# Retention products of a hybrid decoder layer, spread over all 96 attention halves in place of the first 80

## The diff under test

A round has six halves in place of five, with the 32 matmuls of a tile cut 5, 5, 6, 5, 5, 6. The 16 rounds then cover halves 0 to 95. The loops of all engines go on to index 104, behind the last attention half, for what is left of the last tiles' retention. In a round the second reading of the tile's queries moves from half 3 to half 4 and its combination from half 4 to half 5; all else keeps its place in the round.

```diff
     NH = 2 * NB
-    R = 5
-    part = (0, 6, 13, 19, 26, 32)
+    R = 6
+    part = (0, 5, 10, 16, 21, 26, 32)
+    HE = 17 * R + 3
...
     def sp_second(e):
-        for H in range(NH + 1):
+        for H in range(HE):
             i, r = divmod(H, R)
             if H % 2 == 0:
                 values_in(H // 2 + 2)
-            if H % 2 == 0 and H:
+            if H % 2 == 0 and 0 < H <= NH:
                 block_done(H // 2 - 1)
...
     def pe_second(e):
-        for H in range(NH + 1):
+        for H in range(HE):
             i, r = divmod(H, R)
             if H < NH:
                 score(*divmod(H, 2))
             if own(i):
                 for u, lo, hi in chunks(i, r):
                     pe_product(e, u, lo, hi)
-            if H:
+            if 0 < H <= NH:
                 value(*divmod(H - 1, 2))
...
     def act_second(e):
-        for H in range(NH):
+        for H in range(HE):
             i, r = divmod(H, R)
-            exps(*divmod(H, 2))
+            if H < NH:
+                exps(*divmod(H, 2))
...
     def dve_second(e):
-        for H in range(NH + 1):
+        for H in range(HE):
...
-            if r == 3 and own(i):
+            if r == 4 and own(i):
                 dve_read(e, ("qr", P_OWN + i))
-            if H % 2 == 0 and H:
+            if H % 2 == 0 and 0 < H <= NH:
                 out(H // 2 - 1)
...
     def pool_second(e):
-        for H in range(NH + 1):
+        for H in range(HE):
...
-            if r == 4 and own(i):
+            if r == 5 and own(i):
                 pool_combine(e, ("qr", P_OWN + i))
...
-            if H >= 66 and H % 2 == 0:
+            if H % 2 == 0 and 66 <= H <= NH:
                 n = H // 2 - 33
```

## The computation

```python
q_a, k_a, v_a, q_r, k_r, v_r, g_r = in_projection(x, w_in)
o_att = mix_dilations([dilated_branch_prompt(q_a, k_a, v_a, w, d, rel_bias)
                       for w, d in ((128, 1), (512, 4), (2048, 16))])
o_ret, state = retention_prompt(rotary(q_r, pos), rotary(k_r, pos) * DK_RET ** -0.5, v_r)
y_ret = retention_output(o_ret, g_r)
y = layer_output(x, o_att, y_ret, w_out, ...)
# retention of one chunk of 128 tokens, per head
scores = (q @ k.T) * decay
o = scores @ v + (q @ state) * q_decay
state = gamma ** 128 * state + k_dec.T @ v
```

## Baseline

| what | before |
|---|---|
| median of 3 runs | 1312.72 us (1304.49 to 1320.94) |
| the profiled execution | 1305.73 us |
| its span on the slowest core | 1304.2 us |
| TensorE busy | 1072.6 us (82%) |
| VectorE busy | 563.0 us (43%) |
| ScalarE busy | 369.9 us (28%) |
| GpSimd busy | 583.2 us (45%) |
| mean granted TensorE clock, slowest core | 0.916 |

### One profiled run, no edit

The page is one execution under the profiler, slowest core; times in us unless marked ns, Lnnn a source line. Parts: engine busy times, 40 slices in busy tenths (PEclk is TensorE's granted clock), DMA queues, the critical chain, the costliest instruction groups (busy, mean ns, idle before and its releaser), DMA issues.

```text
span 1304.2 us, 22599 instructions; the slowest of 8 cores (1288.2 to 1304.2 us)
## 1 busy us (share of the span) xinstructions
PE 1072.6 (82%) x6998; PEld 542.7 (42%) x6998; DVE 563.0 (43%) x1394; ACT 369.9 (28%) x567; POOL 583.2 (45%) x704
## 2 busy tenths in 40 slices
PE   2687889999339999887534299998999899989995
PEld 1344546434215555544411144444444444444442
DVE  0132324223646788887647500486027702760022
ACT  0122222322004656665512223021321132213200
POOL 5374756553003344357611166232763277326722
PEclk9798999999669999999566699998999999999998
DMA  9889854875235667565579978122872178106401
GB/s 149 129 125 156 150 107 89 184 185 139 80 79 151 162 154 163 125 182 151 178 190 196 226 129 139 42 82 81 138 137 97 66 138 152 56 32 121 84 33 49
DMA packets 98587, 163.89 MB, mean 126 GB/s; under 512 B 11836, under 2 KB 54076, under 8 KB 97448
## 3 DMA queue, kind: packets, MB, share of 16 engines
q0 software_dynamic: 31952, 74.24, 35.4%
q1 hardware_dynamic: 64208, 79.79, 21.5%
q10 hardware_dynamic: 2312, 8.41, 1.6%
HBM read 196.74 MB, written 39.88 MB: 181 GB/s over the span
## 4 chain that ended last, share of the span: by engine, by line
PE 67%; DMA 10%; DVE 9%; issue 5%; POOL 4%; ACT 3%; SPq 1%; POOLq 1%; DVEq 0%; ACTq 0%
PE pp L1605 18%; PE pp L1632 17%; PE pp L571 13%; PE pp L547 5%; PE pp L1578 4%; DMA arenaZ<-GS 2%; DMA arenaX<-w_in 2%; PE pp L1244 2%; ACT arenaX L1321 1%; DMA arenaY<-c_cs 1%; PE pp L1621 1%; DMA vp<-arenaY 1%; DVE arenaX L1378 1%; POOL arenaX L849 1%; POOL gT L877 1%
## 5 line engine op out<-in xcount | busy, mean ns | idle before, releaser
L571 PE MATMUL pp<-arenaX,arenaY 128*128 128x512 bf16 (+2 forms) x1080 | 255.2, 384 | 17.8 <-DMA arenaX<-w_in 10.3
L1605 PE MATMUL pp<-arenaY 128*128 128x512 bf16 x1024 | 234.4, 388 | 13.1 <-ACT arenaY L1688 13.1
L1632 PE MATMUL pp<-arenaX,arenaY 128*128 128x512 bf16 x1024 | 223.1, 379 | 2.2 <-POOL arenaY L1856 2.2
L1856 POOL TENSOR_TENSOR arenaY<-arenaY 128x512 bf16<-128x512 f32 x128 | 132.7, 1037 | 99.9 <-ACT arenaY L1705 99.8
L571 PEld LDWEIGHTS pp<-arenaX,arenaY 128*128 128x128 bf16 x1080 | 100.9, 101 | 136.7 <-issue 47.4
L1605 PEld LDWEIGHTS pp<-arenaY 128*128 128x128 bf16 x1024 | 99.3, 99 | 132.1 <-issue 23.8
L1632 PEld LDWEIGHTS pp<-arenaX,arenaY 128*128 128x128 bf16 x1024 | 99.6, 98 | 121.2 <-issue 3.1
L1321 ACT ACTIVATE arenaX<-pp,negm 128x1024 bf16<-128x1024 f32 x96 | 107.1, 1116 | 135.4 <-PE pp L1244 125.2
L835 POOL TENSOR_TENSOR arenaY<-arenaY 128x256 bf16<-128x256 f32 (+4 forms) x76 | 47.1, 620 | 200.4 <-DVE arenaY L752 200.1
L1705 ACT ACTIVATE arenaY<-pp 128x512 f32<-128x512 f32 x128 | 76.4, 597 | 163.7 <-PE pp L1605 123.4
L1378 DVE TENSOR_TENSOR arenaX<-arenaX,arenaY 128x1024 bf16<-128x1024 bf16 x96 | 86.1, 897 | 57.2 <-ACT arenaX L1321 53.7
(11 more groups left out here) (195 smaller groups left out, 1492.0 us busy)
## 6 DMA issues: line engine op xcount, KB each, us to landing
arenaY<-w_up POOLq DMA_DIRECT2D x64, 512.0 KB, 5.8
arenaY<-xt POOLq DMA_DIRECT2D x49, 256.0 KB, 7.0
arenaX<-VV SPq DMA_DIRECT2D x69, 130.0 KB, 3.5
arenaY<-OB SPq DMA_DIRECT2D x32, 260.0 KB, 3.1
arenaX<-w_down POOLq DMA_DIRECT2D x8, 1024.0 KB, 16.0
arenaX<-w_in POOLq DMA_DIRECT2D x28, 256.0 KB, 16.5
arenaX<-xt POOLq DMA_DIRECT2D x26, 256.0 KB, 6.2
arenaZ<-xo SPq DMA_DIRECT2D x11, 512.0 KB, 4.1
```

The lines of the kernel that those rows point to most:

```text
L571: ins = e.matmul(out[:, c0:512], lhsT=x_t[:, c, :], rhs=wj[j][:, c, c0:512], start=c == 0, stop=c == 7)
L1605: ins = e.matmul(ps[use % 4], lhsT=wup[rk % 4][:, k % 2, c, :], rhs=x1T[:, c, :], start=c == 0, stop=c == 7)
L1632: ins = e.matmul(ps[use % 4], lhsT=hT[:, c, t * 128:(t + 1) * 128], rhs=wdn[:, c, half * 512:(half + 1) * 512], start=c == 0, stop=c == 31)
L1856: e.tensor_tensor(out=hT[:, k, :], in0=relu_t[hk % 2], in1=relu_t[hk % 2], op=ALU.mult).then_inc(s_hT, 1)
```

## On the chip

About level: a run takes 0.47% more time than it did.

The changed kernel is slower by half a per cent. Its median is 1321.35 us, that of the kernel before 1315.56 us, over 20 runs each; the ratio is 1.0047 with a 95% interval of 1.0026 to 1.0068, or about 6.2 us. The profiled executions have spans of 1312.6 us (after) and 1304.2 us (before) on their slowest cores, which are two different cores. (Executions in which the cores of one die ran at a lower clock are left out of all ratios.)

The account below looks back on a forecast made before the run. The prediction took TensorE to set the attention's pace while products run beside it. 22 us saved, less 9 for the tail and 3 for late rounds, gave 10 us less: 1303 us, between 1290 and 1317 us.

Parts of the forecast that it names:

- thin end: Attention's last 16 halves, without products, 614.25 to 651.67 us; from half 85 each takes about 2.1 us; the change removes it.
- TensorE sets the pace, so one more half costs 0.6 to 1.1 us in a round: Attention rounds: 16 sixth halves add 14 us where 36.3 us go, so the last exponential starts some 22 us earlier.
- Late rounds: GpSimd is busy 18.3 of 23 us and may stretch a round of six, 3 us off: Late attention rounds: GpSimd's load may lengthen rounds of six, so 3 us are taken off the gain.
- The tail costs 9 us: Behind the last attention block: the last tile's retention, 15 us plus 3 us store, where 9.2 us go today.
- The output stage only moves with it: Output stage: it starts behind a 32.5 us load that only moves with the attention's end, so the gain passes through.
- a round is bound by its waits, 1319 us: Attention rounds: waits bind, not TensorE; sixth halves cost 34 us against 36.3 saved, plus 9 us tail; no own chance given.
- the ring: Attention halves without products: score, exponential and weighting wait for each other, about 2.1 us a half from half 85 on.

## Looking back

### Why the prediction was wrong

**Main cause.** The kernel became 6.2 us slower (ratio 1.0047) because the longer rounds cost nearly as much as the thin end that they replaced, and a tail was added: by the medians over the eight cores, the attention got 4.5 us shorter and what follows it up to the output stage's first load 9.7 us longer. The largest avoidable part of the rounds' cost is an order on GpSimd: from half 66 on, the normalisation of an attention block stands ahead of the query combination in every round, and key reading, weighting and TensorE's products wait behind it. With only that order turned round, the changed kernel took 0.9952 of the time before, 12.5 us less. The same edit in the unchanged kernel, whose rounds of five meet that order only every second time, gave 4.2 us.

**"TensorE sets the pace, so one more half costs 0.6 to 1.1 us in a round": this step failed.** 16 sixth halves were to cost 14 us, with 3 us allowed for late rounds, against 36.3 us saved. On the slowest cores the 96 halves take 264.37 us after the change where the first 80 took 228.5 us before (385.71 to 614.25): 35.8 us for 16 more halves (32.0 by the medians over the eight cores). The last exponential starts 0.5 us earlier, counted from the first (4.5 us by the medians), and not 19 us. Of the 35.8 us, 3.4 are in the first round; the rest, but for a few tenths, falls in three places:

- In the ten rounds before half 66, a round takes 15.13 us with TensorE busy 13.66 (a tenth of 151.34 and 136.56). The window of the kernel before over its twelve rounds from half 5 to 65 reads

```profile
404.70:566.74 162.04, 151.10 (x1630) 87.76 (x1629) 132.71 (x268) 99.54 (x119) 67.08 (x81) 1.00 0.64 152
```

  which is 13.50 us and 12.59 busy for a round. TensorE's own work grew by 1.07 us, at the top of the estimate; the round grew by 1.63 us, 16.3 us in all. An engine that is busy 93% of a round still has seams, and the new half brought one of its own. What makes up this 0.56 us is not settled: with the transposes moved a half later the rounds did not get shorter.
- Two rounds that ran before half 65 now run behind it, where the stored branches are added and a round was longer already, 15.84 us against 13.50: 4.7 us that the kernel before showed and the sum left out.
- In the four full rounds from half 66, a round takes 18.77 us against 15.84, 2.9 us more. That makes 11.7 us in four rounds. With the normalisation moved behind, three of them take 15.84 us; the same edit shortens rounds of five too, and with it in both kernels a sixth half still costs 1.9 us in such a round (16.35 against 14.4, medians over the eight cores).

**"Late rounds: GpSimd is busy 18.3 of 23 us and may stretch a round of six, 3 us off": right place, wrong reason and size.** GpSimd's busy share is lower after the change (13.5 of 19.3 us in one late round). What counts is what stands ahead of the instruction that others wait for: 13.3 us of VectorE's waits for the query combination, in five rounds, against 2.8 us before. Four of the five, 9.5 us, stand behind a normalisation. The first, 3.8 us, stands behind the addition of the stored branches, which waited for their load; it stayed, at 3.6 us, with the normalisation moved. No busy share shows this; the order in the code and the waits do.

**"The tail costs 9 us": right.** It measured 18.84 us against 9.23, 9.6 us more. Put behind the last block alone, with rounds of five, it took 7.5 us more behind the last exponential and gave 4.8 us back in the thin end; the timed runs, 1.0023 of the time before (0.9995 to 1.0051), agree with the difference. Some 2 us of the 9.6 belong to GpSimd's order: with the normalisation moved the tail took 16.3 us.

**"The output stage only moves with it": right.** Its 32.5 us load took 32.15 us, and the first up-projection matmul came 6.0 us later (756.6 against 750.6 us).

**The rival, "a round is bound by its waits, 1319 us", came nearest to the time.** It charged 2.1 us for every sixth half, the ring of score, exponential and weighting, 34 us in all against the 32.0 to 35.8 us measured. The early rounds paid 1.6 us, the late ones 2.9 us (2.2 by the medians), and 1.9 us with the normalisation moved in both kernels. So its sum came out, but in the late rounds a part of it is GpSimd's order and not the ring. Whether the ring is the rest is not shown: no run changed it alone.

### What to carry to other kernels

When a static schedule for several in-order engines gets a new period, write down for each engine what stands directly ahead of the instructions that the next engine waits for; an even period can put a slow foreign step there in every round where an odd one did so in every second. The marginal price of a step is the growth of the round, not of the pacing engine's busy time: here 1.63 us against 1.07 us. Work moved behind a loop costs its whole chain of latencies; how long the same chain took inside the loop, 14.7 us here, gave a fair estimate of the 18.8 us, store included.

### What the runs showed of the hardware

The short waits of the late rounds cost clock as well. In TensorE's timeline after the change, six products ahead of the seam and the next six behind its transposes read

```profile
609.92 1.47 PE L571 MATMUL pp<-arenaX,arenaY 128*128 128x512 bf16 x6
...
619.72 2.57 PE L571 MATMUL pp<-arenaX,arenaY 128*128 128x512 bf16 x6
```

so the six behind took 1.1 us more. The granted clock was 0.82 to 0.91 in the full late rounds. With the normalisation moved it was 1.00 in the last three of them, and 0.83 in the first, where the key reading still waited 3.6 us. Ahead of the slow six the engine had stood 1.5 us for the key reading, with only two products and short matmuls behind that wait. The Trainium skill says in "TensorE: Matmul & The Clock Gate", section "HAM oscillation — how this bites in real kernels", that waits between groups of matmuls can throttle the engine again every time; the trace agrees in kind, with shorter waits, on VectorE and GpSimd, where the page's example has DMA waits of 3 to 5 us.
